# Sixteen unit buffers instead of fifteen in a hybrid decoder block, with the bias, the doubled places and V's results laid over other tensors, and an early hold on the weight loads

## The chip, the cores and the metric

One Trainium2 chip, all 8 NeuronCores, one launch. Each core computes 64 of the 512 output rows and shares nothing with the others. The time is device microseconds of the slowest core. Lower is better.

## The reference, cut to what matters

```python
n = rms_norm(x, norm1_w)                                   # x (512, 1024)
z, xbc, dt_raw, uv, gates = split(n @ w_in)                # 2048, 3072, 32, 2048, 2048 columns
xbc = silu(causal_dwconv(xbc))                             # -> xs (2048), B (4 x 128), C (4 x 128)
y_a = rms_norm((ssd_chunked(xs, softplus(dt_raw + dt_bias), -exp(a_log), B, C) + d_skip * xs) * silu(z))
u, v = split(gelu(uv + uv_b))
y_b = u * (causal(w_spatial) @ layer_norm(v) + b_spatial)
h = x + (g_a * (y_a @ w_a) + g_b * (y_b @ w_b)) @ w_out    # g = sigmoid(gates + b_gate)
out = rms_norm(h + (silu(a_up) * v_up) @ w_down)           # a_up, v_up from causal_dwconv(rms_norm(h) @ w_up)
```

Everything is float32.

## The kernel before, in words

**Work.** Every core reads the whole of the weights, about 94 MB. They come as 85 units of 1 MB, [128, 4 x 512], in the order `ORDER`: B, C, z0, X0, u, z1, X1, gb, z2, X2, ga, z3, X3, then pa (branch a), V, pa, pb, wo, and last the up and down units. A name is followed by its halves: `z00` and `z01` are units 4 and 5, `X00` and `X01` 6 and 7, `u00` is 8, `X10` is 14, `X11` 15, `z21` 21, `z31` 29, `V00` to `V11` 36 to 39, `down10` is the last, 84.

**Two kinds of units.** The units in `SPLIT` (B, X, V) are multiplied in three passes: ACT copies a quarter of the unit rounded (`whi`, L422, in order by `hi_to`), DVE writes the rest (`wlo`, L610, `lo_to`) and PE runs matmuls 128x512 (L986 to L1010, L1216 to L1223). There are only four `whi` slots, so quarter q waits for quarter q-4 to be used. All other units are used by PE straight from the buffer, in 64 pairs of weight load and matmul with 66 columns (L1031, function `window`) or, for down, in 8 pairs with 512 columns (L1321).

**Buffers and the load queue.** Unit u lies in `raw[u % LOADS]`, LOADS = 15. `wlo` lies at the same place. SP issues all the loads in order. From u = LOADS on, each load waits on `units_done`, which PE raises at the end of every unit:

```python
if u >= LOADS:
    sp_eng.wait_ge(units_done, HELD.get(u - LOADS, u - LOADS) + 1)
```

`HELD` replaces, for the units X11 to z21 and X21 to z31, the unit waited for by the last one of the stretch, so the loads that would follow these wait for the end of z21 and of z31 and then go together. Two small loads stand in the same queue: `v_bias` (the bias of V, broadcast to all partitions, 512 KB) after the load of unit B1 + LOADS, and x's window, after that of V11 + LOADS.

**Beside the projections.** PE mixes small jobs (`JOBS`) into them, which go to two PSUM banks in turn. Job n waits until the bank of job n-2 has been freed. In X01 these are `cb0` (after quarter 0), `cb1` and `sums`, `cb2`, `cb3` (L1094). ACT frees them, in this order of its program:

```python
for t in range(PT):                          # PT = 3
    wait_bank(act, f"cb{t}")
    A(bc[:, t, :, :], bank4(f"cb{t}"), ACT.Copy).then_inc(free_bank(f"cb{t}"), 1)
    hi_to(17 + t)
    if t == 1: ...                           # exp of "sums", frees its bank
```

`hi_to(17)` is quarter 16, the first quarter of unit X10.

**The V stage.** After V01 and V11, `v_rows` (ACT and DVE) brings V's results with bias and GELU into `va` and `vb`, and ACT issues three DMAs (`load_spatial`, L551 to L553: `sp`, `sp2`, `bsp`) between the two GELUs of the first half. POOL waits for all three (`late_in`) and masks `sp`. PE needs that in `spatial_rows` (L1239), after V11 and pa02. `seg` holds the decays of the scan, 32 heads x 66 columns; the last reader of a group j of them is POOL's product `mm` (`m_ready`). `xs` holds x of the scan, last read by the transposes `xt33` and by `skip`.

Of the kernel before, what the change touches and what calls it, by code (L numbers as in the profile page):

```python
# [64 lines left out]

BURSTS = [("X11", "z21"), ("X21", "z31")]
# [7 lines left out]
LOADS, HIGHS = 15, 4  # L74
# [32 lines left out]
def build_program(nc):  # L107
# [16 lines left out]
    with ExitStack() as ctx:  # L124
# [24 lines left out]
        v_bias = sb("v_bias", [P, D])  # L149
# [12 lines left out]
        vboth = sb("vboth", [P, KD, P], F32R)  # L162
        xs = sb("xs", [P, 4, S])
        xw = sb("xw", [P, PT, W])
        bc = sb("bc", [P, PT, NG, ROWS])
        seg = sb("seg", [P, NH * ROWS])
# [21 lines left out]
        xk = lambda k: seg[:, k * S:(k + 1) * S] if k < 4 else xw[:, k - 4, :] if k < 7 else flat_bc[:, 0:S]  # L188
        sq = lambda k: (xs[:, k, :] if k < 4 else v_bias[:, (k - 4) * S:(k - 3) * S] if k < 6 else
# [15 lines left out]
        va, vb = seg[:, 0:D], seg[0:64, D:2 * D]  # L205
# [4 lines left out]
        mixed = four(late_part(BLOCK4))  # L210
        assert at[0] <= 2 * KD * S
# [3 lines left out]
        flat_xs = flat(xs)  # L215
        sp, sp2, bsp = (eight(flat_xs[0:n, i * KD * ROWS:(i + 1) * KD * ROWS]) for i, n in enumerate((P, 64, P)))
# [3 lines left out]
        down = v_bias[0:OWN, :]  # L220
        fnw = flat(xw)[0:OWN, 0:D]
# [96 lines left out]
        def _(sp_eng):  # L318
            sp_eng.dma_start(par[:, :], chan).then_inc(par_in, 16)
            for u in range(NU):  # L320
                if u >= LOADS:
                    sp_eng.wait_ge(units_done, HELD.get(u - LOADS, u - LOADS) + 1)
                if u < 2:
# [15 lines left out]
                if u == U["B1"] + LOADS:  # L339
                    sp_eng.dma_start(v_bias[:, :], bias_in.partition_broadcast(P)).then_inc(bias_in_place, 16)  # L340
# [68 lines left out]
        def _(act):  # L409
# [113 lines left out]
            for j in range(1, NG):  # L523
# [12 lines left out]
                if j == 2:  # L536
                    act.wait_ge(t1_lo, KD)
                    for i in range(2):
                        A(vboth[:, :, 64 * i:64 * i + 64], t1[:, i, :].rearrange("p (k s) -> p k s", k=KD)[:, :, VB:VA],
                          ACT.Copy).then_inc(both_ready, 1)  # L540
# [3 lines left out]
            decay_rows(NG - 1)  # L544
            hi_to(8 * NG + 20)

            def load_spatial():

                wait_bank(act, f"xt{NG - 1}{PT}")
                act.wait_ge(skip_ready, NG)  # L550
                act.dma_start(sp.rearrange("p g t -> p (g t)"), sp_in[0]).then_inc(late_in, 16)  # L551
                act.dma_start(sp2.rearrange("p g t -> p (g t)"), sp_in[1, 0:64]).then_inc(late_in, 16)
                act.dma_start(bsp.rearrange("p g t -> p (g t)"), sb_in.partition_broadcast(P)).then_inc(late_in, 16)  # L553

            def v_rows(c):
# [3 lines left out]
                if c == 0:  # L559
                    act.wait_ge(m_ready, NG)  # L560
                A(vb[:, cut], wide[64:P, 2 * c + 1, :], ACT.Copy).then_inc(vb_low, 1)
                for i, v in enumerate((va, vb)):
                    act.wait_ge(v_sum, 2 * c + i + 1)
                    A(v[:, cut], v[:, cut], GELU).then_inc(wide_free[2 * c + i], 1)
                    if c == 0 and i == 0:
                        load_spatial()
                    if c == 0 and i == 1:
# [31 lines left out]
        def _(dve):  # L599
# [219 lines left out]
            def v_rows(c):  # L819
# [3 lines left out]
                if c == 0:  # L823
                    dve.wait_ge(m_ready, NG)
# [596 lines left out]
```

## Time and profile before

| | us |
|---|---|
| median of 2 runs | 390.8 (389.75 to 391.85) |
| profiled execution, its own time | 389.47 |
| its span on the slowest core (core 4) | 387.4 |
| spans of the 8 cores | 356.2 to 387.4 |
| PE busy / DVE / ACT, of the span | 90% / 48% / 32% |
| bytes read from HBM by a core | 93.32 MB, 242 GB/s over the span |

The profiled execution took 389.47 us, 2.1 us more than the span of its slowest core and 1.3 us less than the median. All times below are from the start of the span, on core 4 where no core is named.

### The profile page before, as it was taken

What the parts mean: (1) busy time and instruction counts of PE and PEld (TensorE: products, weight loads), DVE (VectorE), ACT (ScalarE), POOL (GpSimd) and SP (SyncE); (2) the same over time, 40 slices, a digit from 0 to 9 for tenths busy, and PEclk for the clock granted to TensorE, in tenths of its full rate; (3) what the DMA queues carried; (4) which work ended last, traced back from release to release, by engine and by line L of the source; (5) the groups of instructions that cost most, each with busy time, mean ns of one, the idle gap of its engine ahead of it and who ended that gap; (6) DMA issues with size and microseconds to landing.
All of it is one profiled execution on the core that took longest, in us unless ns stands there. A gap on an engine that the chain in (4) does not pass through costs nothing.

```text
span 387.4 us, 11238 instructions; the slowest of 8 cores (356.2 to 387.4 us)
## 1 busy us (share of the span) xinstructions
PE 348.9 (90%) x5098; PEld 294.5 (76%) x5098; DVE 184.2 (48%) x368; ACT 122.3 (32%) x214; POOL 26.9 (7%) x44
## 2 busy tenths in 40 slices
PE   5999799999999999999999999996965798869992
PEld 4876788886988998889988877786965777746870
DVE  2685939174013681229423888692201082223453
ACT  3731627346621454115722456310000020000003
POOL 1031002012000000001000100100000010000000
PEclk9999988888888888888889999997869979998997
DMA  7999999997923007980199985977899999999201
GB/s 162 270 324 349 338 319 335 368 332 260 286 121 108 2 3 221 330 320 4 62 308 332 343 305 204 260 242 269 230 320 332 321 293 320 335 338 354 91 3 27
DMA packets 15983, 94.30 MB, mean 243 GB/s; under 512 B 2048, under 2 KB 2304, under 8 KB 5568
## 3 DMA queue, kind: packets, MB, share of 16 engines
q1 hardware_dynamic: 15568, 92.92, 72.6%
q10 hardware_dynamic: 368, 0.68, 1.0%
q8 instruction: 40, 0.66, 0.6%
q14 instruction: 7, 0.06, 0.0%
HBM read 93.32 MB, written 0.26 MB: 242 GB/s over the span
## 4 chain that ended last, share of the span: by engine, by line
PE 84%; issue 8%; ACT 2%; DVE 2%; DMA 1%; ACTq 0%; SPq 0%; POOLq 0%; POOL 0%; DVEq 0%
PE narrow L1031 34%; PE wide L1008 10%; PE wide L1009 10%; PE wide L1010 10%; PE wide L1321 4%; PE aux L1140 2%; DMA seg<-x_cols 1%; PE aux L1155 1%; PE aux L1120 1%; PE wide L986 1%; PE wide L988 1%; PE wide L987 1%; PE aux L1094 1%; PE wide L1216 1%; PE aux L1129 1%
## 5 line engine op out<-in xcount | busy, mean ns | idle before, releaser
L1031 PE MATMUL narrow<-late,raw 128*64 128x66 f32 x1920 | 69.1, 237 | 16.8 <-issue 16.0
L1031 PEld LDWEIGHTS narrow<-late,raw 128*64 128x64 f32 x1920 | 67.6, 152 | 21.8 <-issue 20.6
L610 DVE TENSOR_TENSOR wlo<-raw,whi 128x512 fp32r<-128x512 f32 x56 | 38.7, 701 | 69.3 <-ACT whi L422 69.2
L1008 PE MATMUL wide<-t,whi 128*128 128x512 f32 x144 | 64.1, 445 | 1.8 <-DVE t L628 1.8
L1009 PE MATMUL wide<-t,whi 128*128 128x512 f32 x144 | 61.4, 426 | 0.0
L1010 PE MATMUL wide<-t,wlo 128*128 128x512 f32 x144 | 61.3, 426 | 0.0
L422 ACT ACTIVATE whi<-raw 128x512 fp32r<-128x512 f32 x56 | 34.2, 627 | 71.0 <-PE wide L1010 57.5
L1031 PEld LDWEIGHTS narrow<-nwin,raw 128*64 128x64 f32 x1408 | 48.7, 154 | 6.8 <-issue 6.8
L1031 PE MATMUL narrow<-nwin,raw 128*64 128x66 f32 (+1 forms) x1408 | 50.8, 240 | 2.0 <-issue 2.0
L669 DVE SCALAR_TENSOR_TENSOR xs<-wide,par,xs 128x511 f32<-128x511 f32 (+2 forms) x60 | 40.0, 737 | 0.0
L1008 PEld LDWEIGHTS wide<-t,whi 128*128 128x128 f32 x144 | 30.7, 213 | 9.1 <-issue 3.2
L1010 PEld LDWEIGHTS wide<-t,wlo 128*128 128x128 f32 x144 | 30.7, 213 | 6.5
L1009 PEld LDWEIGHTS wide<-t,whi 128*128 128x128 f32 x144 | 30.8, 214 | 5.7 <-issue 0.2
L1321 PE MATMUL wide<-raw,seg 128*64 128x512 f32 x88 | 24.2, 633 | 2.1 <-issue 1.8
L922 DVE TENSOR_TENSOR seg<-narrow,late 128x264 f32<-128x264 f32 x11 | 4.8, 432 | 43.2 <-PE narrow L1031 36.4
L585 ACT ACTIVATE xs<-xs 128x128 f32<-128x128 f32 x11 | 3.4, 310 | 61.8 <-DVE xs L937 61.8
L1031 PE MATMUL narrow<-ys,raw 128*64 128x66 f32 x512 | 17.3, 226 | 4.4 <-issue 4.4
L1031 PEld LDWEIGHTS narrow<-ys,raw 128*64 128x64 f32 x512 | 16.0, 139 | 6.1 <-issue 6.1
L765 DVE TENSOR_TENSOR xw<-aux,wgt 128x512 f32<-128x512 f32 x12 | 8.3, 691 | 20.2 <-PE aux L1140 20.2
L435 ACT ACTIVATE xs<-wide,par 128x512 f32<-128x512 f32 x20 | 13.9, 776 | 10.6 <-DVE wide L657 10.6
L1321 PEld LDWEIGHTS wide<-raw,seg 128*64 128x64 f32 x88 | 8.0, 145 | 9.3 <-issue 8.2
L441 ACT ACTIVATE xs<-xs 128x512 f32<-128x512 f32 x20 | 11.5, 623 | 8.3 <-DVE xs L669 8.2
(196 smaller groups left out, 371.4 us busy)
## 6 DMA issues: line engine op xcount, KB each, us to landing
raw<-units SPq DMA_DIRECT2D x81, 1024.0 KB, 12.1
raw<-units SPq DMA_DIRECT2D x8, 256.0 KB, 7.9
raw<-units SPq DMA_DIRECT2D x4, 512.0 KB, 12.6
seg<-x_cols SPq DMA_DIRECT2D x4, 256.0 KB, 8.3
xw<-x_cols SPq DMA_DIRECT2D x3, 256.0 KB, 7.3
v_bias<-biases SPq DMA_DIRECT2D x1, 512.0 KB, 32.5
xs<-spatial ACTq DMA_DIRECT2D x1, 264.0 KB, 4.5
xs<-spatial_b ACTq DMA_DIRECT2D x1, 264.0 KB, 5.8
```

The lines of the kernel that those rows point to most:

```text
L422: A(high(q), loaded_unit(u)[:, QUARTERS[kk]], ACT.Copy).then_inc(hi_ready, 1)
L435: A(xs[:, f, :], wide[:, f, :], ACT.Identity, bias=col(C_CAB + tile + f), scale=col(C_CAW + 72 + tile + f)).then_inc(first_tap, 1)
L441: A(xs[:, f, :], xs[:, f, :], ACT.Silu).then_inc(silu_ready, 1)
L610: V.tensor_tensor(low_unit(u)[:, part], loaded_unit(u)[:, part], high(q).bitcast(F32), ALU.subtract).then_inc(lo_ready, 1)
L669: ins = V.scalar_tensor_tensor(xs[:, f, back:S], wide[:, f, 0:S - back], col(C_CAW + 24 * (3 - back) + tile + f), xs[:, f, back:S], ALU.mu ...
L765: V.tensor_tensor(by_head(xw[:, t, :] if t < PT else xwin[:, :]), by_head(bank(f"xt{j}{t}")), per_head(w, P), ALU.mult).then_inc(free_bank ...
L1008: MM(wide[:, f, :], high(q)[:, cut], th(k, 0, S), start=first, stop=False)
L1009: MM(wide[:, f, :], high(q)[:, cut], tl(k, 0, S), start=False, stop=False)
L1010: ins = MM(wide[:, f, :], wl, th(k, 0, S), start=False, stop=last)
L1031: ins = MM(o[t * 64:(t + 1) * 64, f * n:(f + 1) * n], weights(u, kk, f * P + t * 64, f * P + (t + 1) * 64), rows(kk), start=first and kk = ...
L1140: ins = turn(b[:, f * P:(f + 1) * P], xs[:, f, t * P:(t + 1) * P], ident[:, :])
L1321: ins = MM(wide[kk * OWN:(kk + 1) * OWN, c, :], fdn[:, 2 * d + kk, :], weights(u, 2 * c + kk, 0, W), start=d == 0, stop=last)
```

## The change

`LOADS` goes from 15 to 16. The 8 KB a partition for the sixteenth buffer come from two tensors that lose their own place, `v_bias` and `vboth` (both 4 KB). `vboth` (places of the norm's rows, doubled for V) lies over the first 1024 columns of `seg`, `v_bias` over the next 1024. V's results `va`, `vb` move from `seg` to `xs`; `sp` and `sp2` move from `xs` to `xw`, `bsp` to `nwin`, `down` to the late region. The first four pieces of x lie in buffer 15 instead of in `seg`. With this go new waits and other places in the queues:

- SP holds the load of unit u00 (and all behind it) until PE has finished z01.
- The bias is loaded by ACT's queue after `m_ready` of the last group, `bsp` by SP's queue after the load of unit z31 + LOADS.
- ACT issues `sp` and `sp2` after the second GELU and two more high quarters, and waits for the job `off3` before them.
- ACT waits for `m_ready` 3 before the two copies to `vboth`, and for `xt33` and `skip` instead of `m_ready` before `v_rows(0)`.

```diff
-LOADS, HIGHS = 15, 4
+LOADS, HIGHS = 16, 4
-        v_bias = sb("v_bias", [P, D])
-        vboth = sb("vboth", [P, KD, P], F32R)
+        with nc.sbuf_tensor("vboth", [P, KD, P], F32R) as vboth:
+            pass
         seg = sb("seg", [P, NH * ROWS])
-        xk = lambda k: seg[:, k * S:(k + 1) * S] if k < 4 else xw[:, k - 4, :] if k < 7 else flat_bc[:, 0:S]
-        sq = lambda k: (xs[:, k, :] if k < 4 else v_bias[:, (k - 4) * S:(k - 3) * S] if k < 6 else
+        xk = lambda k: raw[LOADS - 1][:, k * S:(k + 1) * S] if k < 4 else xw[:, k - 4, :] if k < 7 else flat_bc[:, 0:S]
+        sq = lambda k: (xs[:, k, :] if k < 4 else seg[:, (k - 4) * S:(k - 3) * S] if k < 6 else
-        va, vb = seg[:, 0:D], seg[0:64, D:2 * D]
+        v_bias = seg[:, D:2 * D]
+        down = late_part(D)[0:OWN, :]
-        sp, sp2, bsp = (eight(flat_xs[0:n, i * KD * ROWS:(i + 1) * KD * ROWS]) for i, n in enumerate((P, 64, P)))
+        va, vb = flat_xs[:, 0:D], flat_xs[0:64, D:2 * D]
+        sp, sp2 = (eight(flat_xw[0:n, i * KD * ROWS:(i + 1) * KD * ROWS]) for i, n in enumerate((P, 64)))
+        bsp = eight(flat(nwin)[:, 0:KD * ROWS])
-        down = v_bias[0:OWN, :]
...
                 if u >= LOADS:
                     sp_eng.wait_ge(units_done, HELD.get(u - LOADS, u - LOADS) + 1)
+                elif u == U["u00"]:
+                    sp_eng.wait_ge(units_done, U["z01"] + 1)
...
-                if u == U["B1"] + LOADS:
-                    sp_eng.dma_start(v_bias[:, :], bias_in.partition_broadcast(P)).then_inc(bias_in_place, 16)
+                if u == U["z31"] + LOADS:
+                    sp_eng.dma_start(bsp.rearrange("p g t -> p (g t)"),
+                                     sb_in.partition_broadcast(P)).then_inc(late_in, 16)
...
                     act.wait_ge(t1_lo, KD)
+                    act.wait_ge(m_ready, 3)
...
             decay_rows(NG - 1)
+            act.wait_ge(m_ready, NG)
+            act.dma_start(v_bias, bias_in.partition_broadcast(P)).then_inc(bias_in_place, 16)
             hi_to(8 * NG + 20)
             def load_spatial():
-                wait_bank(act, f"xt{NG - 1}{PT}")
-                act.wait_ge(skip_ready, NG)
+                wait_bank(act, f"off{NG - 1}")
                 act.dma_start(sp.rearrange("p g t -> p (g t)"), sp_in[0]).then_inc(late_in, 16)
                 act.dma_start(sp2.rearrange("p g t -> p (g t)"), sp_in[1, 0:64]).then_inc(late_in, 16)
-                act.dma_start(bsp.rearrange("p g t -> p (g t)"), sb_in.partition_broadcast(P)).then_inc(late_in, 16)
...
                 if c == 0:
-                    act.wait_ge(m_ready, NG)
+                    wait_bank(act, f"xt{NG - 1}{PT}")
+                    act.wait_ge(skip_ready, NG)
...
-                    if c == 0 and i == 0:
+                    if c == 0 and i == 1:
+                        hi_to(8 * NG + 22)
                         load_spatial()
-                    if c == 0 and i == 1:
                         hi_to(8 * NG + 24)
...
                 if c == 0:
-                    dve.wait_ge(m_ready, NG)
+                    wait_bank(dve, f"xt{NG - 1}{PT}")
                     dve.wait_ge(bias_in_place, 16)
```

## Rows read from the trace of the kernel before

**Rows 1.** The page's busy times and slices, and the view of the cores.

```profile
PE 348.9 (90%) x5098; PEld 294.5 (76%) x5098; DVE 184.2 (48%) x368; ACT 122.3 (32%) x214; POOL 26.9 (7%) x44
...
DMA  7999999997923007980199985977899999999201
...
core 3: 356.2 us, clock 0.987
core 4: 387.4 us, clock 0.886
core 7: 386.8 us, clock 0.895
```

**Rows 2.** The last load on SP's queue (L330), one issue.

```profile
L330 SPq DMA_DIRECT2D raw<-units x1: 562/562/562, 349.9 to 349.9; - x1
DMA to landing us min/median/max: 12.1/12.1/12.1
```

**Rows 3.** PE's timeline, core 4; in brackets the idle time before.

```profile
37.84 6.45 PE L1031 MATMUL narrow<-nwin,raw 128*64 128x70 f32 x202
46.30 2.14 PE L1031 MATMUL narrow<-nwin,raw 128*64 128x66 f32 x54 [2.00 <-issue]
48.37 0.35 PE L1084 MATMUL aux<-ident,mm 128*128 128x128 f32 x1
...
74.74 1.18 PE L1094 MATMUL aux<-cwin,xs 128*128 128x66 f32 x8
...
248.63 0.50 PE L1216 MATMUL wide<-whi,t 128*128 128x512 f32 x1 [0.26 <-DVE wlo L610]
253.15 0.71 PE L1239 MATMUL aux<-xs,ones 128*128 128x264 f32 x2
266.17 1.73 PE L1031 MATMUL narrow<-ys,raw 128*64 128x66 f32 x40 [3.18 <-issue]
377.87 1.94 PE L1321 MATMUL wide<-raw,seg 128*64 128x512 f32 x8 [0.30 <-POOL seg L403]
```

**Rows 4.** PE's timeline, core 7.

```profile
46.34 2.14 PE L1031 MATMUL narrow<-nwin,raw 128*64 128x66 f32 x54 [0.78 <-issue]
...
361.69 0.86 PE L1031 MATMUL narrow<-late,raw 128*64 128x66 f32 x21 [1.23 <-issue]
```

**Rows 5.** The DMA queues in 44:45: packets, MB, share.

```profile
q8 instruction: 1, 0.02, 6.0%
```

**Rows 6.** Two stretches: PE, PEld, DVE, ACT, POOL busy, PE's clock, DMA share, GB/s.

```profile
42.40:48.50 6.10, 4.10 (x115) 3.87 (x111) 6.10 (x11) 2.58 (x4) 0.00 (x0) 0.84 1.01 351
130.00:140.00 10.00, 10.00 (x292) 9.96 (x293) 9.85 (x16) 5.26 (x10) 1.23 (x1) 0.81 0.01 3
```

**Rows 7.** Load issues (L332) after z21 and z31: count, then time to landing.

```profile
L332 SPq DMA_DIRECT2D raw<-units x4: 439/457/484, 148.6 to 150.1; - x4
DMA to landing us min/median/max: 14.0/17.8/21.5
...
L332 SPq DMA_DIRECT2D raw<-units x3: 446/668/705, 192.8 to 194.0; - x3
DMA to landing us min/median/max: 17.6/20.5/22.3
```

**Rows 8.** ACT's timeline, in X01 and in the V stage.

```profile
66.20 0.62 ACT L422 ACTIVATE whi<-raw 128x512 fp32r<-128x512 f32 x1
70.13 0.39 ACT L488 ACTIVATE bc<-aux 128x264 f32<-128x264 f32 x1 [3.31 <-PE aux L1094]
...
230.73 1.28 ACT L517 ACT_TABLE_LOAD   x1 [0.45 <-DVE sqacc L793]
...
242.69 0.60 ACTq L553 DMA_DIRECT2D xs<-spatial_b  x1
```

**Rows 9.** DVE's timeline: the first reader of the bias.

```profile
240.49 0.74 DVE L826 SCALAR_TENSOR_TENSOR seg<-wide,rst,v_bias 128x512 f32<-128x512 f32 x1
```

**Rows 10.** The page's DMA issues: KB each, median us from issue to landing.

```profile
xs<-spatial_b ACTq DMA_DIRECT2D x1, 264.0 KB, 5.8
```

More of the change, by code:

```diff
@@ L214, in build_program @@
         scaled_rows = seg[:, KF * OWN:KF * OWN + 2 * BLOCK4].rearrange("p (b f r) -> p b f r", b=2, f=4)
-        flat_xs = flat(xs)
-        sp, sp2, bsp = (eight(flat_xs[0:n, i * KD * ROWS:(i + 1) * KD * ROWS]) for i, n in enumerate((P, 64, P)))
+        flat_xs, flat_xw = flat(xs), flat(xw)
+        va, vb = flat_xs[:, 0:D], flat_xs[0:64, D:2 * D]
+        sp, sp2 = (eight(flat_xw[0:n, i * KD * ROWS:(i + 1) * KD * ROWS]) for i, n in enumerate((P, 64)))
+        bsp = eight(flat(nwin)[:, 0:KD * ROWS])
         cv = flat_xs[:, 0:8 * OWN].rearrange("p (b f n) -> p b f n", b=2, f=4)
@@ L219, in build_program @@
         down_low = flat_xs[0:OWN, D:2 * D]
-        down = v_bias[0:OWN, :]
-        fnw = flat(xw)[0:OWN, 0:D]
+        fnw = flat_xw[0:OWN, 0:D]
         sink = xwin[0:OWN, :]
```

## The prediction

> **What bounds the kernel now.** I read the page's busy times and the view of the cores first. PE is busy 90% of the span, no other engine half of it [rows 1]. The slowest core is core 4; core 7 is 0.6 us behind it, so a gain on core 4 alone would be worth 0.6 us at most [rows 1].
>
> Next question: does PE ever wait for a weight unit? That is what a sixteenth buffer could cure. The DMA line of the slices is near full for most of the span, but it has holes, where the loads wait for buffers and not the reverse [rows 1]. The last load of all is issued at 349.9 and lands 12.1 later, at 362.0 [rows 2]; PE starts its unit, down10, at 377.87 [rows 3]. So the last unit lies ready for 15.9 us, five units' worth. In PE's timeline I looked at every gap of over 0.25 us behind the first units: none stands at the start of a unit that had not landed.
>
> What are the gaps then? In PE's timeline the window units run without a break until, at 44.3, PE stands still for 2.00 us after 202 matmuls [rows 3]. C is 128 pairs and z00 is 64, so this is 10 into z01: inside a unit, where the code has no wait. The releaser is "issue". At 266.17 it is the same, 3.18 us, 24 matmuls into a unit [rows 3]. Into the first gap falls the one packet of the instruction queue, in 44 to 45 [rows 5], while the loads fill the DMA engines (share 1.01) [rows 6]. In 130 to 140, with the loads held (3 GB/s), PE issues 292 matmuls with no gap [rows 6]. I read this as PE's instructions coming late when the loads fill the DMA engines. So PE is bound by its own work plus these stalls; the depth of the buffer does not enter.
>
> The Trainium skill has two rules on this. "DMA: Bandwidth & Descriptors", section on queues and rings, says that a DMA engine goes round between the queues and drains a whole packet of one before the next; the trace agrees in that the fetch is late by about one unit's share and no more. "Runtime: NRT & Kernel Launch", section on instruction fetch mechanics, says that fetch is mostly hidden; the 2.00 us gap speaks against it, and if it held here the first term below would be nothing.
>
> **The change, part by part.**
>
> *The sixteenth buffer.* Before, unit u is loaded when unit u-15 is used up; now unit u+1 is loaded at that same event. The traffic in time stays the same, its index moves by one. More lead for PE, which waits for no load: 0. At the end the loads stop one unit, about 3 us, earlier. Then the last fetch stall that falls under load shrinks: on core 7 there is one of 1.23 us before 361.69 [rows 4], of which perhaps 0.8 goes; on core 4 I take 0. Bounds 0 and -1.2.
>
> *The hold at u00.* Before, the loads behind X01 run on without a pause. Now nothing is issued between X01 (in flight until about 42) and the end of z01, at 48.4, where PE goes on to the next job (L1084) [rows 3]. Two effects.
>
> First, the stall at 44.3. Its fetch ran in 44 to 45 behind unit 8's packets. With the queue of the loads empty from about 42 it runs earlier. Gain between 0 and the whole gap: 2.00 us on core 4 [rows 3], 0.78 on core 7 [rows 4]. I take the whole, as the stretch 130 to 140 with its empty queue has no gap [rows 6].
>
> Second, the loads come later. The two releases of held loads show what a restart costs. After z21 (145.6) the seventh unit is issued at 150.1 and lands 21.5 later, at 171.6, which is 26.0 after the release. After z31 (189.5) the seventh is issued at 194.0 and lands 22.3 later, at 216.3, 26.8 after [rows 7]. The seventh unit behind the new hold is X10. ACT needs it for quarter 16, which it copies at 66.20, in its program between freeing the bank of `cb0` and that of `cb1` [rows 8]. X10 will land at 48.4 + 26.0 to 26.8 = 74.4 to 75.2, and ACT stands there some 8 us. Queued behind: the copy of `cb1` (before at 70.13), quarter 17, the exp of `sums`. PE waits for the bank of `cb1` in order to start `cb2`, at 74.74 or 26.3 after z01 [rows 3]. The bank is free at landing + 0.62 (quarter 16) + 0.39 (copy) [rows 8] + about 0.1 for semaphores, so 27.1 to 27.9 after z01: PE loses 0.8 to 1.6 us. I take 1.3. Bounds: 0 if X10 comes 1 us sooner than after either release, 3 if it comes 1.4 later. DVE waits behind quarter 16 too, but its next urgent work is the conv after X01, some 4 us on; ACT's three further pieces (0.62, a table load of 1.28 and the short exp) fit in before `cb3`. From u00 on PE's lead over the loads is over 20 us, and the loads catch up in the hole of 112 to 145 [rows 1], so nothing more of it remains by z21.
>
> *The bias on ACT's queue.* It is issued after the last decay's exp, where ACT's sequencer would stand in a table load of 1.28 us from 230.73; the nearest issue, a broadcast too, takes it 0.60 [rows 8]. Hidden: 0, and 0.6 if not. 264 KB broadcast landed in 5.8 us [rows 10]; for 512 KB I estimate at most double, 11.6, and nearer 7 as part is fixed. Issued at 231 it lands at 238, and DVE reads it at 240.49 [rows 9]: 0, with 2.1 us at the bound of 11.6. `m_ready` of the last group has been there for 10 us, and `m_ready` 3 also.
>
> *The spatial loads.* `bsp` in SP's queue, past seven units released at z31, lands by about 217, long before need: 0. `sp` and `sp2` go some 2.5 us later than before, at 244, land by 250, are masked in 1.2 and needed at 253.15 [rows 3]: 0, and about 2 us of slack. In return ACT's second GELU no longer stands behind the three issues (the last of them 0.60 us at 242.69 [rows 8]). It feeds the high quarters, DVE's order and the 0.26 us gap before V11's third quarter [rows 3]: -0.3.
>
> *Places alone* (x in buffer 15, `va`, `vb`, `down`): same instructions, same sizes, 0. ACT's and DVE's new wait for `xt33` ends with V01, for which they wait anyway.
>
> **The sum.** Core 4: -2.0 + 1.3 - 0.3 = -1.0, from 387.4 to 386.4. Core 7: -0.8 + 1.3 - 0.3 - 0.8 = -0.6, from 386.8 to 386.2. The slowest core gives -1.0, so 388.5 for the profiled execution of 389.47; that one lay 1.3 below the median, so 389.8.
>
> **Rivals.**
>
> *A: the tail is bound by loads after all.* Then a unit more of lead is worth one unit's load time, 1.05 MB at the 351 GB/s of a full stretch [rows 6], 3.0 us: 387.8 alone, 386.8 with the sum. For it: the DMA share is full from 280 to 360 [rows 1]. Against: 15.9 us of lead at the end.
>
> *B: slower, by the restart.* The place is ACT's wait for X10 ahead of the bank of `cb1`. It decides once X10 lands over 25.2 us after z01; each microsecond more is one on PE. If X10 takes 29 (3.8 lost) and the gap at 44.3 stays as it is, the sum is +3.8 - 0.3: 394.3; with the bank free at 27.9 (1.6 lost) and no gain from the gap, 392.1. For it: both releases already lie past the point. Against: it needs the fetch to stay late with an empty queue.
>
> *C: the gap in z01 is no matter of the loads.* Then it stays at 2.00 us, and only +1.3 - 0.3 remain: 391.8. For it: one packet in one window is little to go by. Against: the stretch without loads and without a gap [rows 6]. (The rule of the Trainium skill on instruction fetch, named above, would come out here too.)
>
> *D: the clock falls otherwise.* Core 3 ran at a mean 0.987 and needed 356.2, core 4 at 0.886 [rows 1], so 31 us lie in the clock. If the pause in the loads changed which cores are slowed, it could be worth 20 us to either side: 371 or over 400. For it: the granted clock differs between cores that run the same program. Against: the pause leaves PE busy.
>
> **How the numbers follow.** Forecast of -1.0 with its small terms (388.5 to 391): 0.62. A: 0.1. B: 0.12. C: 0.12. D: 0.04. The range takes in A and C and the milder part of B, and one microsecond for the spread of the two runs shown: 386.8 to 392.6. 2% or 7.8 us, about what a measurement of this kernel can tell from no change, is reached by D alone: faster 0.02, slower 0.02, same 0.96.
>
> **What would show it.** In the new profile: DMA at zero between about 42 and 48; the gap inside z01 gone or under 0.5 us; ACT's quarter 16 waiting for a DMA until about z01 + 26, and a PE gap of 0.8 to 1.6 us before `cb2`, released by ACT; unit times equal from X10 to V; the loads over 3 us earlier at the end with PE's last work no earlier by it. The prediction is wrong if PE's gap before `cb2` is over 3 us, if the bias lands after DVE asks for it, or if the stalls from 262 to 360 change in number or length by more than a microsecond or two in sum.

## The result, and the profile after

The changed kernel took 375.96 us (median of 11 executions, 373.33 to 397.21), the kernel before 390.66 (10, 389.69 to 397.19), on the same chip: 0.9585 of the time, interval 0.9534 to 0.9636. Ratios leave out executions in which one die ran over 1% longer than the other at a lower clock; medians and the counts of cores below are over all executions. The forecast was 389.8, with a range of 386.8 to 392.6, so the measured time lies outside it.

The page of the changed kernel: span, the engines' busy times, then PE's granted clock and the DMA share in 40 slices of 9.3 us. Below the last "..." are three of its cores.

```profile
span 373.8 us, 11238 instructions; the slowest of 8 cores (363.0 to 373.8 us)
...
PE 330.7 (88%) x5098; PEld 277.8 (74%) x5098; DVE 183.7 (49%) x368; ACT 122.9 (33%) x214; POOL 25.2 (7%) x44
...
PEclk9999999879999999999999699997988599989997
DMA  7999399999996019970999897498999699999001
...
core 3: 373.8 us, clock 0.943
core 4: 365.3 us, clock 0.952
core 7: 363.0 us, clock 0.977
```

The eight spans went from 356.2 to 387.4 before [rows 1] to 363.0 to 373.8. Cores 4 and 7 lost 22 and 24 us; core 3, the one that had run at 0.987, needs 17.6 more and is now the slowest. So two things happened: something large that only some cores had is gone, and something smaller that all have was added.

**The large one** is in the granted clock. Windows of the kernel before (columns as in [rows 6]): core 3, then core 4, over the same 159 us.

```profile
44.00:203.00 159.00, 155.55 (x2142) 133.66 (x2140) 86.10 (x157) 75.16 (x130) 10.97 (x12) 1.00 0.75 255
```

```profile
44.00:203.00 159.00, 156.21 (x1822) 134.77 (x1819) 74.66 (x138) 67.60 (x120) 9.78 (x11) 0.81 0.64 214
40.00:42.00 2.00, 2.00 (x74) 2.00 (x70) 2.00 (x5) 2.00 (x5) 0.00 (x0) 1.00 1.01 336
44.00:46.00 2.00, 0.29 (x8) 0.14 (x4) 2.00 (x4) 1.01 (x2) 0.00 (x0) 0.81 1.00 315
```

PE is equally busy on both, but core 4 issues 320 matmuls fewer: each is longer, at 0.81 of the 2.4 GHz. It fell between 42 and 44, with the DMA engines full and PE, DVE and ACT all busy, and stayed there for 160 us. Cores 0, 1, 4, 5, 6 and 7 did this before; cores 2 and 3 did not. In the profile after the change none does. Core 3 of the changed kernel:

```profile
40.00:42.00 2.00, 2.00 (x75) 2.00 (x73) 2.00 (x4) 0.94 (x2) 0.00 (x0) 1.00 0.13 49
42.40:48.50 6.10, 5.93 (x80) 5.11 (x76) 6.10 (x11) 3.65 (x6) 0.00 (x0) 1.00 0.51 141
50.00:68.00 18.00, 17.52 (x92) 14.63 (x90) 9.29 (x29) 7.48 (x11) 2.56 (x3) 1.00 0.99 314
68.00:72.20 4.20, 0.00 (x0) 0.00 (x0) 0.29 (x1) 0.95 (x3) 0.00 (x0) 0.99 0.95 334
72.20:79.00 6.80, 6.79 (x20) 5.73 (x21) 2.04 (x4) 2.90 (x5) 0.00 (x0) 0.51 1.01 345
79.00:205.00 126.00, 124.30 (x1841) 106.39 (x1840) 64.63 (x106) 59.50 (x106) 7.61 (x9) 1.00 0.74 239
```

The stretch 42.4 to 48.5 answers to [rows 6]: DMA 0.51 for 1.01, the clock 1.00 for 0.84.

**The small one** stands at 68 to 79: no matmul for 4.2 us, then 6.8 us at half clock (1.2 GHz), which cost 3.3 us (6.8 x 0.49). All eight cores have it: over 68 to 80 each shows a mean clock of 0.72. PE's timeline on core 3 has its cause in brackets.

```profile
36.30 6.33 PE L1040 MATMUL narrow<-nwin,raw 128*64 128x70 f32 x202
42.80 1.85 PE L1040 MATMUL narrow<-nwin,raw 128*64 128x66 f32 x54 [0.17 <-issue]
44.57 0.65 PE L1093 MATMUL aux<-ident,mm 128*128 128x128 f32 x4
...
72.21 1.98 PE L1103 MATMUL aux<-cwin,xs 128*128 128x66 f32 x8 [4.68 <-ACT bc L495]
...
242.80 0.71 PE L1248 MATMUL aux<-xw,ones 128*128 128x264 f32 x2
...
364.25 1.94 PE L1330 MATMUL wide<-raw,seg 128*64 128x512 f32 x8 [0.31 <-POOL seg L410]
```

Core 3 also has half clock at other places, behind its longer stops for "issue". PE and two windows of it:

```profile
209.57 7.86 PE L1040 MATMUL narrow<-ys,raw 128*64 128x66 f32 x168 [4.81 <-issue]
```

```profile
200.00:220.00 20.00, 15.19 (x336) 14.07 (x336) 14.83 (x26) 8.58 (x13) 1.21 (x1) 0.83 0.87 264
280.00:300.00 20.00, 15.21 (x329) 14.72 (x328) 1.47 (x6) 0.70 (x3) 0.55 (x1) 0.74 0.80 274
```

The stops for "issue" in its window units are about as many microseconds as before in sum (20.9 us on this core, 22.2 on core 3 before), but fewer and longer (11, the longest 4.8, for 15 and 2.4), and those of 4.81 and 3.34 us are followed by the half clock that these windows show. PE's arrivals tell where the 17.6 us of core 3 lie: the job `cb3`, behind `cb2`, starts 7.3 later than before (79.08 for 71.78), the row of 64 pairs at 200.10 is 7.0 late (193.11 before), the one at 240.78 is 11.7 late (229.09), and down10 17.6 (364.25 for 346.65). So 7 are there behind the stretch at 68 to 79 (its 8.0, less what the gap in z01 gave back), and the rest comes from 200 on. This is one execution of each kernel. Other cores of the changed kernel differ behind 200, hence their 363.0 to 373.8.

In z01 itself the gap is 0.17 us for 2.00 and 0.78 [rows 3, 4]. Ahead of `cb2` PE waits 4.68 us, and 3.0 to 5.5 over the eight cores. ACT's timeline tells why, and below it (behind the "...") is the bias's issue, with DVE's first read of it in a fence of its own.

```profile
59.74 0.39 ACT L495 ACTIVATE bc<-aux 128x264 f32<-128x264 f32 x1 [0.46 <-PE aux L1103]
71.25 0.63 ACT L429 ACTIVATE whi<-raw 128x512 fp32r<-128x512 f32 x1 [11.11 <-DMA raw<-units]
71.78 0.37 ACT L495 ACTIVATE bc<-aux 128x264 f32<-128x264 f32 x1
...
219.47 1.28 ACT L524 ACT_TABLE_LOAD   x1
220.60 0.38 ACTq L554 DMA_DIRECT2D seg<-biases  x1
```

```profile
230.65 0.74 DVE L835 SCALAR_TENSOR_TENSOR xs<-wide,rst,seg 128x512 f32<-128x512 f32 x1
```

ACT stands 11.11 us in front of quarter 16, as X10 lands at 71.2; the copy that frees the bank of `cb1` is queued behind it. Of SP's queue, the loads issued after the hold, the last load of all, and then the page's rows of the two small loads (KB, median us to landing):

```profile
L338 SPq DMA_DIRECT2D raw<-units x11: 328/527/905, 44.7 to 50.5; - x11
...
L336 SPq DMA_DIRECT2D raw<-units x1: 1043/1043/1043, 335.3 to 335.3; - x1
...
DMA to landing us min/median/max: 11.8/11.8/11.8
...
seg<-biases ACTq DMA_DIRECT2D x1, 512.0 KB, 6.8
nwin<-spatial_b SPq DMA_DIRECT2D x1, 264.0 KB, 23.3
```

### The profile page after: what moved, and what is told of

Its sections match the earlier page's. It is cut to its first block, busy times and chain, and to the rows that moved or that the text cites. A ratio compares the mean times of both kernels' runs of the same rounds, so it can differ in the third digit from the quotient of the medians.

```text
span 373.8 us, 11238 instructions; the slowest of 8 cores (363.0 to 373.8 us)
## 1 busy us (share of the span) xinstructions
PE 330.7 (88%) x5098; PEld 277.8 (74%) x5098; DVE 183.7 (49%) x368; ACT 122.9 (33%) x214; POOL 25.2 (7%) x44
## 4 chain that ended last, share of the span: by engine, by line
PE 77%; DMA 8%; issue 8%; SPq 2%; ACT 2%; DVE 1%; POOLq 0%; POOL 0%; DVEq 0%; ACTq 0%
PE narrow L1040 34%; PE wide L1017 8%; PE wide L1018 8%; PE wide L1019 8%; DMA raw<-units 6%; PE wide L1330 4%; DMA cwin<-w_dt 2%; PE aux L1149 2%; PE aux L1164 2%; PE wide L1225 1%; PE aux L1129 1%; PE wide L1230 1%; PE wide L1226 1%; PE wide L1227 1%; PE wide L1229 1%
## 5 line engine op out<-in xcount | busy, mean ns | idle before, releaser
L1017 PE MATMUL wide<-t,whi 128*128 128x512 f32 x144 | 59.9, 416 | 2.5 <-DVE t L637 2.3
L1018 PE MATMUL wide<-t,whi 128*128 128x512 f32 x144 | 57.1, 397 | 0.0
L1019 PE MATMUL wide<-t,wlo 128*128 128x512 f32 x144 | 57.1, 396 | 0.0
L1040 PEld LDWEIGHTS narrow<-nwin,raw 128*64 128x64 f32 x1408 | 42.7, 137 | 4.6 <-issue 4.5
L1040 PE MATMUL narrow<-nwin,raw 128*64 128x66 f32 (+1 forms) x1408 | 44.8, 223 | 0.3 <-issue 0.3
L1017 PEld LDWEIGHTS wide<-t,whi 128*128 128x128 f32 x144 | 27.6, 192 | 10.1 <-issue 4.6
L1019 PEld LDWEIGHTS wide<-t,wlo 128*128 128x128 f32 x144 | 27.6, 192 | 6.2
L1018 PEld LDWEIGHTS wide<-t,whi 128*128 128x128 f32 x144 | 27.7, 192 | 5.4 <-issue 0.2
L1040 PE MATMUL narrow<-ys,raw 128*64 128x66 f32 x512 | 19.6, 244 | 7.6 <-issue 7.6
L1040 PEld LDWEIGHTS narrow<-ys,raw 128*64 128x64 f32 x512 | 18.5, 158 | 9.1 <-issue 9.1
L1330 PE MATMUL wide<-raw,seg 128*64 128x512 f32 x88 | 22.3, 595 | 2.7 <-issue 2.4
L1330 PEld LDWEIGHTS wide<-raw,seg 128*64 128x64 f32 x88 | 6.1, 137 | 10.4 <-issue 9.2
## 6 DMA issues: line engine op xcount, KB each, us to landing
nwin<-spatial_b SPq DMA_DIRECT2D x1, 264.0 KB, 23.3
```

The source lines that it names most:

```text
L1017: MM(wide[:, f, :], high(q)[:, cut], th(k, 0, S), start=first, stop=False)
L1018: MM(wide[:, f, :], high(q)[:, cut], tl(k, 0, S), start=False, stop=False)
L1019: ins = MM(wide[:, f, :], wl, th(k, 0, S), start=False, stop=last)
L1040: ins = MM(o[t * 64:(t + 1) * 64, f * n:(f + 1) * n], weights(u, kk, f * P + t * 64, f * P + (t + 1) * 64), rows(kk), start=first and kk = ...
L1330: ins = MM(wide[kk * OWN:(kk + 1) * OWN, c, :], fdn[:, 2 * d + kk, :], weights(u, 2 * c + kk, 0, W), start=d == 0, stop=last)
```

## The experiments

Seventeen runs followed, in five groups (the expectations say "call"); each group has one chip and its own runs of the kernel before, and some kernels ran in several groups. Cores came out slowed in pairs (0 and 1, 2 and 3, and so on). I call a pair slowed when its mean clock over the span is under 0.935; a pair with the 160 us at 0.81 has about 0.85 to 0.91. The mark also takes in pairs that fall only late in the span, which cost less; where that matters, I count the pairs whose mean span is 378 us or more. The pairs of one execution are not independent draws, so I lean only on wide differences. "Others" is the median span of the cores in pairs that are not slowed.

| group | kernel | median us | slowed pairs | others |
|---|---|---|---|---|
| main | before | 390.66 | not recorded | |
| | changed | 375.96 | 4 of 48 | 368.9 |
| 1 | before | 394.06 | 49 of 52 | 365.9 |
| | e1 hold alone | 390.26 | 13 of 24 | 368.8 |
| | e2 no pause | 393.85 | 39 of 40 | 364.2 |
| | e3 short hold | 389.91 | 8 of 16 | 364.4 |
| | e4 no wait for X10 | 390.25 | 13 of 24 | 364.4 |
| 2 | before | 393.13 | 88 of 92 | 365.4 |
| | g1 changed | 388.32 | 13 of 32 | 370.0 |
| | g2 filled pause | 392.68 | 41 of 48 | 369.9 |
| | g3 e3 and e4 | 389.32 | 36 of 52 | 362.3 |
| | g4 PE pauses | 395.91 | 14 of 32 | 371.4 |
| 3 | before | 392.87 | 30 of 36 | 365.4 |
| | h1 long hold | 384.67 | 6 of 20 | 368.3 |
| | h2 both pauses | 382.57 | 2 of 24 | 375.0 |
| | h3 as e4 | 369.63 | 1 of 20 | 364.2 |
| | h4 changed | 377.43 | 1 of 24 | 370.2 |
| 4 | before | 374.98 | 29 of 104 | 367.4 |
| | i1 as i2, 15 buffers | 371.27 | 7 of 40 | 364.5 |
| | i2 as e4 | 371.73 | 8 of 44 | 364.8 |
| | i3 i2, filled pause | 376.13 | 15 of 44 | 366.5 |
| 5 | before | 392.42 | 35 of 36 | 363.5 |
| | j1 changed | 392.48 | 22 of 40 | 368.6 |
| | j2 as e2 | 393.15 | 22 of 24 | 362.5 |

Groups 1, 4 and 5 were on one chip at different times. In groups 1, 2, 3 and 5, 200 of the 202 slowed pairs of the kernel before took 378 us or more; in group 4 only 4 of its 29 did.

### First group: which part of the change

*e1*, the kernel before with the hold as its only edit; *e2*, the changed kernel with the hold moved to where it makes no pause.

```diff
+                elif u == U["u00"]:                  # e1, in the kernel before
+                    sp_eng.wait_ge(units_done, U["z01"] + 1)
```

```diff
-                elif u == U["u00"]:                  # e2, in the changed kernel
+                elif u == U["X11"]:
                     sp_eng.wait_ge(units_done, U["z01"] + 1)
```

> The kernel before (15 buffers, nothing moved) with the hold alone: the load of u00 and all behind it wait for the end of z01. Theory H (the pause in the loads between about 42 and 50 us keeps the granted clock at 1.00 where the kernel before falls to 0.81 at 43 us for 160 us): about 374 to 377 us, clock 1.00 from 50 to 68 and from 80 to 200 on all cores, a PE gap of 4 to 5 us before cb2 with a short stretch at half clock behind it. Theory B (the clock's change comes with the sixteenth buffer or the moved tensors): clock 0.81 from 43 to 203, 390 to 392 us. Theory S (the gap of 2.0 us inside z01 is from instructions that come late under full loads): that gap is under 0.5 us under either.

> The changed kernel (16 buffers, all moved tensors) with the hold put at the load of X11 instead of u00, so that the loads go on without a pause in 42 to 50 us. Theory H: the clock falls to 0.81 at 43 us again on most cores, 389 to 392 us, and the gap of about 2 us inside z01 is back. Theory B: 366 to 370 us, as the clock stays and PE does not wait for X10 before cb2. Both expect no PE gap before cb2.

The hold alone takes the slowed pairs from 49 of 52 to 13 of 24; the rest of the change without a pause leaves them at 39 of 40, and its time at 0.9953 of before (0.9896 to 1.001). So the clock belongs to the hold. The times that theory H gave did not come (374 to 377 for e1; 390.26 measured), as half of e1's pairs were still slowed. Two windows of core 4 in e2 show the fall under full load, as before:

```profile
42.00:44.00 2.00, 2.00 (x66) 2.00 (x64) 2.00 (x4) 1.98 (x3) 0.00 (x0) 0.83 0.94 328
44.00:46.00 2.00, 0.88 (x24) 0.73 (x20) 2.00 (x4) 1.32 (x3) 0.00 (x0) 0.81 0.98 340
```

But in e1 the same core falls too, with its own loads standing still:

```profile
42.00:44.00 2.00, 2.00 (x76) 2.00 (x72) 2.00 (x4) 1.98 (x4) 0.00 (x0) 1.00 0.02 8
44.00:46.00 2.00, 2.00 (x68) 2.00 (x66) 2.00 (x5) 1.85 (x3) 0.00 (x0) 0.84 0.03 8
```

The pause makes the fall rarer and does not forbid it. The gap in z01 goes whatever the clock does: in e1's second window PE issues 68 matmuls at 0.84, in e2's 24. And e1 has PE's new wait ahead of `cb2`, here on core 0:

```profile
72.06 1.58 PE L1096 MATMUL aux<-cwin,xs 128*128 128x66 f32 x8 [2.85 <-ACT bc L490]
```

*e3* shortens the pause (loads go on after C, X11 waits for z01); *e4* keeps it and takes ACT's and DVE's early work on X10 away, so that nothing of the small jobs stands behind it.

```diff
-                elif u == U["u00"]:                  # e3
-                    sp_eng.wait_ge(units_done, U["z01"] + 1)
+                elif u in (U["u00"], U["X11"]):
+                    sp_eng.wait_ge(units_done, U["C1" if u == U["u00"] else "z01"] + 1)
```

```diff
                 A(bc[:, t, :, :], ...)               # e4, ACT
-                hi_to(17 + t)
...
-            lo_to(18)                                # e4, DVE
+            lo_to(16)
...
-            lo_to(19)
...
-            lo_to(20)
             norm_rows(1, U["X01"])
+            lo_to(20)
```

> The changed kernel with a short hold: u00 waits only for the end of C1 (about 40.4 us), when loads issued before are still in flight until 43, and X11 waits for z01. The loads then pause for 2 to 4 us at most. Theory H with any pause enough: clock 1.00, X10 lands near 67 us and PE waits about 1 us before cb2: 368 to 371 us. Theory H with the traffic level over z0 and the start of X00 as what counts: the clock falls to 0.81 on some or all cores, 380 to 392 us. Theory B: 367 to 371 us.

> The changed kernel, hold as it is, but ACT copies X10's four high quarters behind the copies of cb1, sums and cb2 instead of between them, and DVE makes their low quarters behind norm_rows of X01. The output is the same. This takes away what PE waits for before cb2. Theory P (PE's own pause of 4 to 5 us at 68 us is only a loss): the pause and the half-clock stretch of 6.8 us behind it go, 8 us less than the changed kernel, 366 to 369 us. Rival Q (PE's pause is what keeps the clock up later on): without it the clock falls to 0.81 from some point between 50 and 90 us on, 380 to 390 us.

On the cores that are not slowed both work: 364.4 for e1's 368.8. The medians (389.91 and 390.25, where 368 to 371 and 366 to 369 were expected) do not show it, because the slowest core decides and half of the pairs were still slowed, those of cores 4 to 7 in e4 all 12 times.

### Second group: is it the load on the DMA engines?

*g1* is the changed kernel again. *g2* keeps the hold but fills most of the pause with 2 MB of loads that nobody needs at that time. *g3* is e3 and e4 together. *g4* leaves the loads running and lets PE pause instead, waiting for X01 ahead of C.

```diff
                 elif u == U["u00"]:                  # g2
+                    for slot in (14, 13):
+                        sp_eng.dma_start(raw[slot][:, :], units[slot]).then_inc(filler, 16)
                     sp_eng.wait_ge(units_done, U["z01"] + 1)
+                elif u == 13:
+                    sp_eng.wait_ge(filler, 32)
```

```diff
             pe.wait_ge(rows_normed, KD)              # g4, in e2
+            wait_loaded(pe, U["X01"])
```

> The changed kernel once more, as it is, as the control for the three others and because the first four experiments ran on a chip whose kernel before took 394.1 us. Counted is a pair of cores (0 and 1, 2 and 3, 4 and 5, 6 and 7), which fell to 0.81 together in every trace so far: the mean clock of a pair under 0.935 is called slowed. Theory H (the pause in the loads makes it rarer that a pair is slowed, and how often depends on the chip): under 60% of the pairs slowed here, against over 90% in the kernel before. Rival C (the gain was one chip's): as many as in the kernel before. The time goes by the slowest pair: 374 us on a chip where none is slowed, 386 to 392 where one is.

> The changed kernel with its pause filled: behind X01, SP loads two more units (X10 and z11, into their own buffers, loaded again later as before), so the DMA engines go on until about 49 us; the hold stays, and the later loads land 1 to 2 us later than in the changed kernel. The output is the same; 2 MB more are read. Theory H (traffic in 40 to 48 us): nearly all pairs slowed again, 389 to 394 us, and the gap of 2 us inside z01 is back. Rival O (the later start of the other loads, or PE's wait before cb2, keeps the clock up, not the missing traffic): pairs slowed as seldom as in the changed kernel, 1 to 2 us more than it.

> The changed kernel with both repairs: u00 waits for C1 instead of z01 (X11 for z01), and ACT copies X10's high quarters behind the bank copies. The output is the same. Theory P (PE's wait before cb2 is only a loss): no PE gap before cb2, cores that are not slowed need 357 to 366 us instead of 361 to 374, 6 to 8 us less than the changed kernel where no pair is slowed; share of slowed pairs as in the changed kernel or somewhat higher for the shorter pause. Rival Q (that wait helps the clock): no gain, more pairs slowed.

> The changed kernel with the hold put at X11, so that the loads do not pause, but with PE standing still instead: it waits for X01's landing (about 42 us) before C, some 5 us. The output is the same. Theory L (what counts is the load of all engines together when C and z0 run beside the loads): fewer pairs slowed than the 39 of 40 of the kernel with the hold at X11 alone, perhaps as few as with the pause in the loads. Rival T (only the traffic counts): over 90% of the pairs slowed and 5 us more than with the hold at X11.

g2 undoes the effect: 41 of 48 pairs slowed against 13 of 32 in g1, and 0.9992 of the time before (0.9942 to 1.0043). Core 4 of g2, windows and then PE:

```profile
40.00:42.00 2.00, 2.00 (x73) 2.00 (x71) 2.00 (x4) 2.00 (x4) 0.00 (x0) 1.00 1.00 320
...
44.00:46.00 2.00, 1.25 (x36) 1.10 (x32) 2.00 (x5) 1.75 (x3) 0.00 (x0) 0.81 0.52 201
```

```profile
46.79 2.14 PE L1045 MATMUL narrow<-nwin,raw 128*64 128x66 f32 x54 [1.53 <-issue]
```

With the traffic, both the 0.81 and the gap inside z01 come back. g4 shows that a pause in the loads is not needed: with the DMA engines full and PE waiting, 14 of 32 pairs are slowed. So what counts is not the traffic alone; that it is the load of PE and the DMA engines together fits both, but no run measures such a sum. The price is high, though, a pause on the critical path and a restart at half clock (core 0, PE and window; the profile books the wait for X01 under "issue"):

```profile
44.59 8.15 PE L1040 MATMUL narrow<-nwin,raw 128*64 128x70 f32 x202 [6.83 <-issue]
```

```profile
44.00:50.00 6.00, 5.41 (x117) 5.44 (x118) 6.00 (x10) 2.29 (x4) 0.00 (x0) 0.63 1.01 340
```

That makes 1.0105 of the time before (1.0033 to 1.0176). g3 has the best cores of the group (362.3) but 36 of 52 pairs slowed: 0.9931 (0.9869 to 0.9992). The shorter pause seems to protect less; e3 and e1 of the first group, 8 of 16 and 13 of 24, do not tell them apart.

### Third group: does PE's wait before `cb2` help the clock?

If a pause of PE at 44 helps, the wait at 68 to 72 might too, and e4 would give up what the change gained. *h3* is e4 again and *h4* the changed kernel. *h1* is e4 with a longer hold and X10 converted later; *h2* has the pause of the loads and that of PE.

h1 also moves DVE's low quarters of X10, behind the conv of X0; the cut below shows SP's and ACT's part.

```diff
-                    sp_eng.wait_ge(units_done, U["z01"] + 1)    # h1, in e4
+                    sp_eng.wait_ge(units_done, U["X00"] + 1)
...
-            hi_to(20)
...
             per_channel("u", 1, ut, C_UB, GELU)
+            hi_to(20)
```

```diff
             pe.wait_ge(rows_normed, KD)              # h2, in the changed kernel
+            wait_loaded(pe, U["X01"])
```

> The changed kernel with the hold lengthened: u00 waits for the end of X00 (about 56 us) instead of z01, so the loads pause from 42 to 63 us. So that PE doesn't wait for X10, ACT and DVE make its high and low quarters only behind the first decays and the conv of X0. The output is the same. Theory L (a pair of cores is slowed when the loads, PE and the others run together at full pace in 37 to 60 us): fewer slowed pairs than the control's, and cores not slowed at 357 to 366 us; the time falls with both. Rival K (only the moment at 43 us counts, so a longer pause adds nothing): the share of the changed kernel, 40%. Rival Q (PE's wait before cb2 is what protects, as the short hold without it had 36 of 52 pairs slowed): 60 to 75% slowed.

> The changed kernel with both pauses: its hold of the loads, and PE waiting for X01's landing before C. Theory L with pauses that add up: clearly fewer slowed pairs than 13 of 32 (changed) and 14 of 32 (PE's pause alone), under 25%, at 3 to 5 us more for a core that is not slowed. Rival: the two replace each other, about 40% slowed.

> The kernel e4 on the chip of the control: hold at u00 for z01, but no wait of ACT for X10, so no PE gap before cb2. Rival Q (the gap of 4 to 5 us at 68 us keeps pairs from being slowed): clearly more slowed pairs than the control's, 55 to 75%. Otherwise (the short hold was to blame in the kernel with both repairs): as many as the control, about 40%. Cores not slowed: 364 us at the median under both, against 369 of the changed kernel.

> The changed kernel as it is, as the control of this call: 20 to 50% of the pairs slowed, 369 to 370 us at the median for cores not slowed. The kernel before beside it: over 90% slowed.

The wait protects nothing here: 1 of 20 pairs slowed without it, 1 of 24 with it. (In the first group, too, e4 and e1 had 13 of 24 each.) Without it the cores need 364.2 instead of 370.2, and with hardly a pair slowed the median follows: h3 369.63, ratio to before 0.9424 (0.9346 to 0.9503), h4 377.43, 0.9575 (0.9483 to 0.9668). h3 beats both kernels. Core 0 of h3, windows, and PE through z01:

```profile
42.40:48.50 6.10, 6.10 (x115) 5.53 (x112) 6.10 (x11) 2.15 (x3) 0.00 (x0) 1.00 0.11 35
68.00:80.00 12.00, 11.65 (x168) 9.34 (x168) 7.33 (x11) 6.21 (x13) 2.48 (x3) 1.00 0.99 340
```

```profile
37.40 7.86 PE L1038 MATMUL narrow<-nwin,raw 128*64 128x70 f32 x256
```

All 256 pairs of C and z0 come without a break, and there is neither the wait nor the half clock. The half clock does not come behind every such stop: on core 4 of h4 PE stands 2.5 us before `cb2`, and the mean clock from 68 to 80 is 1.00; on core 4 of e3, where it stands 1.6 us, it is 0.86; behind the 3.0 to 5.5 us in the profile of the changed kernel it was 0.72 on all cores. A longer pause was no better (h1, 6 of 20, against theory L). Whether two pauses protect better than one can't be told beside a control with 1 of 24 (h2, 2 of 24; the control was expected at 20 to 50%); they cost the cores 4.8 us more than one (375.0 against 370.2): h2 0.9726 (0.9655 to 0.9797).

### Fourth group: the sixteenth buffer

*i1* is the kernel before with the hold and e4's order of ACT's and DVE's work, so 15 buffers and no tensor moved; *i2* is e4 again, *i3* e4 with g2's filler.

```diff
-LOADS, HIGHS = 16, 4                                 # i2
+LOADS, HIGHS = 15, 4                                 # i1, all tensors as in the kernel before
```

> The kernel before with the hold at u00 for z01 and with X10's quarters behind the bank copies, but 15 buffers and no tensor moved. The output is the same. My first theory of the buffer (loads are never what PE waits for late on): 364 us at the median for cores not slowed, as with 16, and the same time as i2 within 1 us where no pair is slowed. Rival A of the prediction (a unit more of lead is worth 3 us): 3 us more than i2.

> The kernel e4 (16 buffers, hold, no wait for X10) as the control of this call: 364 us at the median for cores not slowed, 369 to 371 us where no pair is slowed.

> The kernel e4 with its pause filled by two further loads (X10 and z11 twice). The output is the same. Theory H (the missing traffic is what spares the clock): over 80% of the pairs slowed and 388 to 394 us, while i2 beside it has fewer. Rival: as few as i2.

371.27 with 15 buffers, 371.73 with 16, and 364.5 against 364.8 on the cores not slowed: buffer, bias, spatial loads and places together are worth nothing that can be seen. This group has a surprise in its own kernel before: 374.98, with 29 of 104 pairs slowed, on the chip on which the first group had 394.06 and 49 of 52. Only 4 of the 29 took 378 us or more. In the profiles of i1, i2 and i3 the clock is 0.81 only from 313 to 329 us on, up to the end; core 4 of i2:

```profile
300.00:316.00 16.00, 12.96 (x317) 10.74 (x313) 5.54 (x15) 0.62 (x2) 0.91 (x2) 1.00 1.00 328
317.00:361.00 44.00, 38.75 (x699) 27.18 (x698) 16.50 (x43) 4.26 (x12) 2.73 (x6) 0.81 0.43 155
```

So the fall at 43 us was rare in all of this group's kernels, and the hold had little to save: i2 0.9957 (0.9914 to 0.9999), i1 0.9941 (0.9904 to 0.9979). i3, with the pause filled, is at 1.0037 (0.9986 to 1.0087) and 15 of 44, 3 of them over 378 us. Theory H wanted over 80% and 388 to 394 us of it; that missed, and traffic in the pause alone does not bring the fall at a time when the kernel before hardly falls either.

### Fifth group: the changed kernel beside the kernel before once more

On a chip that slows hardly any pair the change should lose, since its cores are the slower ones when none is slowed. j1 (changed) and j2 (as e2) were to show it. The chip can't be chosen; it was the same one as in the fourth group.

> The changed kernel as it is, once more beside the kernel before: on the chip of the last call the kernel before was hardly ever slowed and took 375.0 us. By the cores not slowed (369.5 us at the median against 365.5 of the kernel before) I expect of such a chip that the changed kernel is 2 to 5 us slower than the kernel before; of a chip that slows nearly every pair of the kernel before, 385 to 390 against 393; of one between, 374 to 378 against 393. Which chip it gets can't be chosen.

> The changed kernel with the hold at X11 (no pause in the loads), beside it: on a chip that slows nobody as fast as the kernel before or up to 1 us faster (375); on any other as slow as the kernel before (392 to 394), so 3 to 15 us over the changed kernel.

This time the chip was not calm: before 392.42 with 35 of 36 pairs slowed. j1 had 22 of 40, j2 22 of 24. j1's time is 392.48, the same as before and over the 385 to 390 expected of such a chip, and 0.7 under j2 instead of 3 to 15. Its cores show why so many fewer slowed pairs are worth nothing here:

```profile
core 0: 366.0 us, clock 0.972
...
core 4: 388.4 us, clock 0.851
...
core 6: 380.5 us, clock 0.890
```

One pair is enough, and cores 4 to 7 were slowed in 17 of 20 cases. Core 4 fell with a DMA share of 0.09 and 0.00 beside it, so low traffic of its own does not save it:

```profile
42.00:44.00 2.00, 2.00 (x72) 2.00 (x69) 2.00 (x4) 1.95 (x4) 0.00 (x0) 0.92 0.09 33
44.00:46.00 2.00, 2.00 (x55) 1.92 (x50) 2.00 (x4) 1.97 (x3) 0.00 (x0) 0.81 0.00 0
```

Cores 6 and 7 of j1 are at 0.81 from 20 us on, long before the pause, which cannot protect them; core 6:

```profile
20.00:22.00 2.00, 2.00 (x12) 1.35 (x14) 1.93 (x5) 0.77 (x2) 0.72 (x1) 0.81 0.85 259
```

j1 also has cores of both kinds before `cb2`. PE's waits for the bank on core 5 (slowed), then on core 1 (not slowed): us in total, times, longest.

```profile
PE aux L1103 <- ACT bc L495: 0.4, 1, 0.4
```

```profile
PE aux L1103 <- ACT bc L495: 5.0, 1, 5.0
```

Cores 4 to 7 wait 0 to 1.7 us, cores 0 to 3 wait 2.9 to 5.5.

## Why the prediction was wrong

**The step that failed** is the one under rival D: "Against: the pause leaves PE busy", with a chance of 0.04 for all that the clock could do. The sum has no term for the clock; it takes for granted that core 4 keeps its 0.81 for 160 us. What happened is rival D's faster side (371; measured 376). PE did stay busy, but a pause in the loads was enough to make the fall rarer (e1 and e2 apart, g2 as the reverse test). How much that is worth is a matter of luck: with 4 of 48 pairs slowed the result was 0.9585 of the time before, with 13 of 32 (g1) 388.32 us against 393.13, with 22 of 40 (j1) nothing. The rows had the hint: [rows 6] shows a mean clock of 0.84 from 42.4 to 48.5 and the DMA engines full, so the clock fell in the very stretch out of which the hold takes the traffic; and [rows 1] shows that it is dear, 356.2 against 387.4 (by the medians of the first group's kernel before, about 21 us of these 31: 365.9 against 387.6). I read "which cores are slowed" as a property of the cores. It is an outcome that the program's load makes likelier or rarer. On cores that stay slowed (pairs with 378 us or more) the change moved the median span by 0.1 us in j1 (386.9 for 387.0) and by 2.7 in g1 (384.1 for 386.8), on either side of the forecast's 1.0.

**X10's wait: mechanism right, size wrong.** X10 landed 26.5 us after the end of z01 (71.16 less 44.66), between the 26.0 and 26.8 read from the two other restarts [rows 7]. But I took PE's arrival, 26.3 us after z01, from a core at 0.81 [rows 3]. At full clock PE is there after 22.9 (67.53 less 44.66). So it waits 4.68 us, not 0.8 to 1.6, and 3.0 to 5.5 over the eight cores, at or over the 3 that the prediction named as its own failure. The slowed cores of j1, with 0 to 1.7 us, have the forecast's size. The term of the sum, +1.3, holds only for the clock that it assumed; the half clock behind the long wait, 3.3 more, was in no step. Of these 8.0 us, the cores get back 6.0 when the wait is removed (h3 against h4). In the end a core that is not slowed is slower than before by 4.6 in g1, 4.8 in h4 and 5.1 in j1, where the sum had it faster by 1.0.

**The gap inside z01: right.** It goes to 0.17 us in the changed kernel and to nothing in h3, and is 1.53 in g2 with the traffic back. The loads restart when z01 ends, so X10 comes earlier by as much, and the gain is kept. Rival C is out.

**The buffer: right at 0.** i1 and i2 agree within 0.5 us, the 3 us of rival A would lie outside both intervals, and the last unit, landed at 347.1 and used at 364.25, lies ready for 17.2 us (before 15.9). Rival A is out.

**The bias: right.** Its issue takes 0.38 us and begins inside a table load of 1.28; it lands 6.8 later, near the lower estimate, at 227.4, and DVE reads it at 230.65. **The spatial loads: right.** `bsp` takes 23.3 us in SP's queue and is in place; PE has no gap before `spatial_rows` at 242.80. The gap of 0.26 us before V11's third quarter [rows 3] is gone on core 4; a term of 0.3 us is too small to be seen in the times.

**The stops from 262 to 360** were to stay within a microsecond or two. On core 4 those for "issue" went from 20.4 to 14.6 us in sum, on core 3 from 14.6 to 15.3. Part of this is that core 4 now does other work in that stretch; from 200 to the end it has 19.0 us of them for 22.3. So this sign of being wrong showed too. The prediction also read such a stop as "about one unit's share and no more"; the kernel before has one of 3.89 us on core 4, at 299.74, over the 3.0 of a unit.

**Rival B** had the right place, and a price near its +3.8 came true on the cores that are not slowed, but by another way: PE came earlier, X10 not later, and the gap in z01 did go. It did not show in the time, which was set by the slowed ones before. How much the change would lose where nothing is slowed was not measured.

**What stays open.** What it is that trips a pair. On one chip the share of slowed pairs of the same kernel was 94%, 28% and 97% at different times (of pairs with 378 us or more 94%, 4% and 94%). Pairs fall with their own loads at rest (e1, j1), and in some profiles at 17 to 20 us, before C, or only behind 260. The other cores' load may count; no experiment separated it. How long the pause has to be is open too (g3, h1), and so is whether the pause in the loads and that of PE add up (h2).

## What to carry to other kernels

Look at the granted clock of every core around an edit before pricing it in microseconds; where a fall begins inside the edited stretch, the sum needs a term for it, of the size of the difference between slowed and unslowed cores. Take the arrival of an engine at a wait from a core at each clock, and add what a stop of PE costs afterwards. And measure such a kernel on several chips and at several times, counting slowed cores: this change is worth 4% on two occasions, 1% on a third (g1) and nothing on a fourth (j1), while taking X10's work out of the way of the small jobs gains 4 to 6 us at the median of the cores that are not slowed (e4 against e1, h3 against h4).

## What the runs showed of the hardware

- A third level of PE's clock, 0.81, between 2.4 and 1.2 GHz. It comes to pairs of cores, mostly at 42 to 45 us, in some profiles at 17 to 20, and then leaves after 159 to 162 us though PE is as busy as before. Such a pair needs some 20 us more (about 385 against 365); one that falls only behind 300 us needs a few. The Trainium skill, "TensorE: Matmul & The Clock Gate", Part 1, "Seeing it yourself", tells of a peak-current limiter that takes a whole die to 13/16 once a third core runs dense matmuls and holds it while the load lasts. The level agrees (13/16 is 0.8125). Here cores 2 and 3 stayed at 0.99 and 1.00 from 44 to 203, beside cores 0 and 1 of their die at 0.81, and all had run matmuls without a stop for over 20 us before; in this the measurement decides.
- Some 6 us with less load, of the DMA engines or of PE, change how often that happens: 83 to 98% of the pairs without them, 4 to 55% with them, 69% with the short pause of g3 (all without the fourth group, in which the kernel before hardly fell).
- The half clock (1.2 GHz) for 6.8 us behind a stop of PE of 4.7 us; half clock also behind stops for "issue" of 4.81 and 3.34 us; none at 68 to 80 where PE does not stop (h3) or stops for 2.5 us (h4, core 4), yet a mean of 0.86 there behind a stop of 1.6 us (e3, core 4).
- PE's gap inside a row of 256 pairs after 202 matmuls depends on the traffic: 2.00 us with the DMA engines full, 0.17 or nothing with the loads at rest.
